# mLSTM core: numerators by channel tile in place of key tile, and three squares within the head

### What does this kernel compute?

```python
s_qk = jnp.einsum('bhte,bhse->bhts', q_, k_) * jnp.exp(dm - m_t[..., None])
num = (w_inter[..., None] * jnp.einsum('bhte,bhef->bhtf', q_, C)
       + jnp.einsum('bhts,bhsf->bhtf', s_qk, v_))
den = w_inter * jnp.einsum('bhte,bhe->bht', q_, n) + jnp.sum(s_qk, axis=-1)
h_out = num / jnp.maximum(jnp.abs(den), jnp.exp(-m_t))[..., None]
...
hh = rms_norm(hh.transpose(0, 2, 1, 3), out_gain.reshape(N_HEADS_C, HEAD_DIM_C))
...
y = (hh + skip * x_c) * jax.nn.silu(z)
return y @ w_out
```

### Which lines change?

On TensorE the loops are exchanged: for each channel tile the key tiles 0 to 2 are run, then the fp32 matmul of the last key tile, then the last low-part matmul, which now closes the sum of that channel tile and signals it. Within a key tile the order is high x high, low value x high, high value x low weight. Channel tile 0 waits for the high parts and low parts of each key tile separately, and for the product of the last key tile within its own run. On ScalarE the squares of channel tiles 0 to 2 move from the start of the next head to the end of their own; that of channel tile 3 stays.

```diff
-                    for j in range(PARTS):
-                        pe.wait_ge(ptl_ready, PARTS * h + j + 1)
-                        pth, ptl = PTH[:, PO[j]:PO[j + 1]], PTL[:, PO[j]:PO[j + 1]]
-                        keys = slice(j * P, j * P + P)
-                        for c in range(HT_):
-                            if h and j == 0:
-                                pe.wait_ge(num_read, HT_ * (h - 1) + c + 1)
+                    for c in range(HT_):
+                        if h:
+                            pe.wait_ge(num_read, HT_ * (h - 1) + c + 1)
+                        for j in range(PARTS):
+                            pth, ptl = PTH[:, PO[j]:PO[j + 1]], PTL[:, PO[j]:PO[j + 1]]
+                            keys = slice(j * P, j * P + P)
                             vh = VH[:, HT_ * h + c, keys]
+                            if c == 0:
+                                pe.wait_ge(pth_ready, PARTS * h + j + 1)
                             pe.matmul(PS[c][:, j * P:], vh, pth, start=(j == 0), stop=False)
-                            pe.matmul(PS[c][:, j * P:], vh, ptl, start=False, stop=False)
                             pe.matmul(PS[c][:, j * P:], VL[:, c, keys], pth, start=False, stop=False)
-                    read_out(pe, (h, "s", TT - 1))
-                    for c in range(HT_):
-                        pe.matmul(PS[c][:, T - P:], VLAST[:, c, :], WT[TT - 1], start=False,
-                                  stop=True).then_inc(num_done, 1)
+                            if c == 0 and j == PARTS - 1:
+                                read_out(pe, (h, "s", TT - 1))
+                            if j == PARTS - 1:
+                                pe.matmul(PS[c][:, T - P:], VLAST[:, c, :], WT[TT - 1], start=False, stop=False)
+                            if c == 0:
+                                pe.wait_ge(ptl_ready, PARTS * h + j + 1)
+                            last = pe.matmul(PS[c][:, j * P:], vh, ptl, start=False, stop=(j == PARTS - 1))
+                        last.then_inc(num_done, 1)
...
                 for h in range(HC):
-                    for c in range(HT_):
-                        square_numerator(h - 1, c)
+                    square_numerator(h - 1, 3)
                     read(h, "q", 0, Q[:, 0, :])
...
                     sum_high_part(h)
-                for c in range(HT_):
-                    square_numerator(HC - 1, c)
+                    for c in range(3):
+                        square_numerator(h, c)
+                square_numerator(HC - 1, 3)
                 denominator(HC - 1)
```

### What did one profiled run look like?

One profiled execution on the slowest core, in us unless ns is written; L12 is line 12 of the kernel. 1 busy time (PEld: TensorE's weight loads), 2 busy tenths in 40 slices (PEclk: granted clock), 3 DMA queues, 4 the chain that ended last, 5 costly groups with the idle time before them and its releaser, 6 DMA issues.

```text
span 1927.0 us, 27069 instructions
## 1 busy us (share of the span) xinstructions
PE 1921.3 (100%) x10752; PEld 1648.5 (86%) x10752; DVE 1345.7 (70%) x1819; ACT 937.6 (49%) x1430; POOL 501.3 (26%) x391
## 2 busy tenths in 40 slices
PE   9999999999999999999999999999999999999999
PEld 7899998877789999988999998877777888999997
DVE  7777776545578777767877876673457566877784
ACT  7444444435565444446444445543545355444542
POOL 1322222242222322223322222300014523222221
PEclk9999999999999999999999999999999999999999
DMA  6555563531236666534666663332300335666653
GB/s 212 158 165 164 169 177 101 178 132 55 86 119 182 178 171 172 153 121 139 189 165 165 189 172 107 99 99 88 98 18 17 99 110 151 191 174 174 171 154 101
DMA packets 114184, 268.04 MB, mean 139 GB/s; under 512 B 11012, under 2 KB 23556, under 8 KB 114060
## 3 DMA queue, kind: packets, MB, share of 16 engines
q1 hardware_dynamic: 94048, 227.95, 35.9%
q0 software_dynamic: 19856, 38.28, 11.7%
q10 hardware_dynamic: 156, 0.10, 0.0%
HBM read 261.55 MB, written 4.73 MB: 138 GB/s over the span
## 4 chain that ended last, share of the span: by engine, by line
PE 99%; DMA 0%; DVE 0%; ACT 0%; issue 0%
PE BANKS L605 12%; PE BANKS L607 11%; PE BANKS L606 11%; PE BANKS L690 10%; PE BANKS L679 7%; PE BANKS L682 7%; PE BANKS L681 7%; PE BANKS L749 6%; PE BANKS L750 6%; PE BANKS L751 6%; PE BANKS L694 5%; PE BANKS L1039 2%; PE BANKS L886 1%; PE BANKS L888 1%; PE BANKS L887 1%; PE BANKS L1030 1%
## 5 line engine op out<-in xcount | busy, mean ns | idle before, releaser
L1710 DVE TENSOR_TENSOR LO<-RING,HI 128x1024 fp32r<-128x1024 f32 (+2 forms) x204 | 219.9, 1078 | 44.8 <-ACT HI L1179 44.5
L605 PE MATMUL BANKS<-XHL,HI 128*128 128x512 f32 x624 | 244.9, 392 | 1.1 <-DVE LO L2224 1.1
L606 PE MATMUL BANKS<-XHL,HI 128*128 128x512 f32 x624 | 243.1, 390 | 0.0
L607 PE MATMUL BANKS<-XHL,LO 128*128 128x512 f32 x624 | 242.9, 389 | 0.0
L2290 POOL TENSOR_TENSOR HL<-TMP,HH 128x512 fp32r<-128x512 f32 x88 | 120.5, 1369 | 361.9 <-ACT HH L1198 361.9
L1192 ACT ACTIVATE TMP<-TMP 128x512 f32<-128x512 f32 x88 | 55.6, 632 | 294.6 <-DVE TMP L1739 294.6
L1179 ACT ACTIVATE HI<-RING 128x1024 fp32r<-128x1024 f32 (+2 forms) x204 | 178.6, 875 | 31.5 <-DMA RING<-down_dram 20.2
L2288 POOL TENSOR_TENSOR TMP<-TMP,RSTD 128x512 f32<-128x512 f32 x88 | 132.4, 1505 | 234.3 <-ACT TMP L1192 234.3
L749 PE MATMUL BANKS<-HH,DHI 128*128 128x512 f32 x488 | 190.7, 391 | 0.0
L750 PE MATMUL BANKS<-HL,DHI 128*128 128x512 f32 x488 | 190.6, 391 | 0.0
L751 PE MATMUL BANKS<-HH,DLO 128*128 128x512 f32 x488 | 189.8, 389 | 0.0
(11 more groups left out here) (257 smaller groups left out, 5005.4 us busy)
## 6 DMA issues: line engine op xcount, KB each, us to landing
RING<-gu_dram SPq DMA_DIRECT2D x174, 512.0 KB, 4.5
ASR<-gu_dram SPq DMA_DIRECT2D x146, 256.0 KB, 3.2
ASR<-gu_dram POOLq DMA_DIRECT2D x73, 512.0 KB, 6.7
DRAW<-down_dram SPq DMA_DIRECT2D x40, 512.0 KB, 4.2
RING<-oin_dram SPq DMA_DIRECT2D x32, 512.0 KB, 3.3
RING<-down_dram SPq DMA_DIRECT2D x32, 384.0 KB, 3.1
DRAW<-down_dram SPq DMA_DIRECT2D x24, 384.0 KB, 4.3
RING<-ein_dram SPq DMA_DIRECT2D x16, 512.0 KB, 3.4
```

What stands on the lines that cost most here:

```text
L605: pe.matmul(PS[bank][:], HI[j][:, c], hi(k), start=(n == 0), stop=False)
L606: pe.matmul(PS[bank][:], HI[j][:, c], lo(k), start=False, stop=False)
L607: last = pe.matmul(PS[bank][:], LO[j][:, c], hi(k), start=False, stop=(n == len(order) - 1))
L1710: dve.tensor_tensor(LO[j][:, cols], RAW[j][:, cols], HI[j][:, cols].bitcast(F32), ALU.subtract).then_inc(lo_ready, 1)
```

### How fast was the old version?

| what | value |
|---|---|
| time, median of 3 | 1928.46 us (1928.39 to 1928.59) |
| profiled execution | 1928.98 us, span 1927.0 us |
| granted TensorE clock, mean | 1.0 |
| busy: TensorE / VectorE / ScalarE / GpSimd | 100% / 70% / 49% / 26% |
| chain that ended last | 99% TensorE |

### What happened to the run time?

Change in run time: +0.13%.

| what | before | after |
|---|---|---|
| time, median of 20 | 1928.7 us | 1931.3 us (1930.64 to 1932.21) |
| ratio, 95% interval | | 1.0013 (1.0007 to 1.0019) |
| profiled span | 1927.0 us | 1929.3 us |
| mLSTM core, first query to first matmul of the output projection | 1397.89 to 1493.84: 95.95 us | 1397.88 to 1496.11: 98.23 us |
| heads 0, 1, 2, 3 | 23.50, 24.15, 24.14, 24.16 us | 23.35, 24.38, 25.24, 25.26 us |

What follows compares the result with a forecast made beforehand. The prediction took TensorE as the limit throughout, without idle time in the mLSTM core; 1.1 us of passages plus 2.0 us of waits made 3.1 us, giving 1931.5 us, range 1929.6 to 1933.0.

Steps and rivals of the forecast that it cites:

- passages from fp32 matmuls back to fp32r ones: TensorE, mLSTM numerators: five passages a head replace two, adding 3 x 0.09 x 4 heads = 1.1 us.
- waiting in channel tile 0: TensorE waits for VectorE's last-key-tile product: 0.1 us in head 1, 0.95 in heads 2 and 3, sum 2.0 us.
- 0.09 us for each passage from fp32 to fp32r: TensorE: first fp32r matmul after fp32 took 0.32 us until the next began, the second 0.23, so 0.09 a passage.
- The early squares are worth nothing: ScalarE's three earlier squares of a head feed work TensorE does not wait for, so nothing was counted.

### Why was the prediction right in time, with one of its two terms wrong?

The change ran the numerators of a head channel tile by channel tile, with the fp32 matmul of the last key tile inside each channel tile. The kernel went from 1928.7 to 1931.3 us, ratio 1.0013 (1.0007 to 1.0019), and the mLSTM core in it, from its first query to the first matmul of the output projection, from 95.95 to 98.23 us in the profiled executions. The forecast was 1931.5 us, from two terms on TensorE: 1.1 us for passages from fp32 matmuls back to fp32r ones (fp32r is the type of the split high and low parts), and 2.0 us of waiting in channel tile 0. The second term was right in mechanism and size; the first was wrong, and that the sum still came near is partly luck.

**The main cause: channel tile 0 waits for the end of VectorE's chain.** It needs the product of the last key tile 1.55 us after a head's first numerator; before the change that product was needed only after all fp32r matmuls, more than 6 us in. It is ready 1.59 us in for head 1, and 2.44 and 2.46 us in for heads 2 and 3 (in head 3 it ends at 1489.72, with the first numerator at 1487.26). TensorE, on which the time hangs throughout, started the fp32 matmul 0.10, 0.95 and 0.96 us late: 2.0 us, the predicted size. With channel tiles 0 and 1 interleaved so that the last key tile comes later, and all else as changed, the wait was gone, the core went back to 95.92 us (heads 1 to 3 72.54 us, 72.45 before and 74.88 with the change) and the kernel took 1929.05 us, ratio 1.0001 (0.9992 to 1.0010).

**Not in the prediction: a wait also lays the weight load bare.** Each of the three waits cost about 0.11 us more than the lateness, 0.33 in all, and as much behind a lateness of 0.10 us as behind one of 0.96. Undisturbed, the weight load of the fp32 matmul starts 0.12 us ahead of it here; after a wait both start together. Timeline of TensorE and of its weight loads (PEld) in the changed kernel, head 0 undisturbed and head 3 after the wait:

```profile
1414.90 0.31 PEld L1071 LDWEIGHTS BANKS<-TMP,VLAST 128*128 128x128 f32 x2
1415.02 0.39 PE L1071 MATMUL BANKS<-TMP,VLAST 128*128 128x128 f32 x2
...
1489.77 0.30 PEld L1071 LDWEIGHTS BANKS<-TMP,VLAST 128*128 128x128 f32 x2 [0.45 <-DVE TMP L2138]
1489.77 0.49 PE L1071 MATMUL BANKS<-TMP,VLAST 128*128 128x128 f32 x2 [0.24 <-DVE TMP L2138]
```

The Trainium skill, page "TensorE: Matmul & The Clock Gate", part 2, "What happens when you issue a matmul", says that weight loads are pulled ahead of running matmuls, so that the next weights load during the present one. The undisturbed pair agrees, with a lead of 0.12 us. That the lost lead is the cost is read from the starts: with a lead of 0.12, 0.03 and 0 us the step from the fp32 matmul to the next one took 0.14, 0.21 and 0.25 us. The middle case is head 1 of a run in which VectorE's scalings of two channel tiles of the head before stood behind the product: its matmul was not late at all.

**The step that failed: 0.09 us for each passage from fp32 to fp32r.** It was read from the first fp32r matmul behind a row of fp32 ones, whose successor started 0.32 us later and not 0.23. Over a whole stretch this 0.09 is no added cost: the record behind an fp32 matmul starts early by as much as its successor is late. An fp32 matmul and a 256-column fp32r one together take 0.34 to 0.35 us, whether the fp32 ones stand in a row or alone among fp32r ones. Head 0, whose numerators have no waits, shows it: its numerators and key sum took 7.73 us before (1413.66 to 1421.39) and 7.76 after (1413.47 to 1421.23), 0.03 us for three passages more. With the four fp32 matmuls back at the end of the head and only the wait kept, that stretch took 7.75 us and the core stayed at 98.22. The term was at most 0.1 us and not 1.1. That 3.1 us were forecast and 2.6 measured is partly luck: the bare weight loads, not forecast, made up 0.3 of the 1.0 that was too much.

In sum over the core: 2.0 of lateness, 0.33 of weight loads and 0.12 of the new order make 2.45 us. The core grew by 2.28, since in the profiled execution of the kernel before head 0 was 0.18 us longer ahead of its numerators, from a weight transfer for the output projection that ScalarE waited for.

**The early squares are worth nothing, as forecast.** ScalarE's program lists the squares in the same order before and after, the last lines of one head and the first of the next; only the signal for channel tiles 0 to 2 comes sooner. With the signals back at the end of the head the core did not change (98.22 against 98.23 us).

**Why heads 2 and 3 wait and head 1 hardly does.** VectorE's low part of key tile 1 took 0.55 us in head 1 and 1.33 in heads 2 and 3, beside GpSimd's 128x512 subtraction. With GpSimd's subtractions held back it took 0.55 and the lateness fell to 0.11, though the kernel stayed at 1931.15 us: the subtractions then slowed VectorE's skip additions, and TensorE waited 1.37 us for query evictions instead. So GpSimd's work makes the difference between the heads, about 0.85 us in each of heads 2 and 3. With two scalings of the head before put behind the product, the lateness was gone in all heads and the core back at 95.95 us (1929.13 us, ratio 1.0003, 0.9994 to 1.0012); in that run the low part also slipped in ahead of GpSimd's subtraction in heads 2 and 3 (0.56 us), so what the scalings alone are worth stays open.

### What carries over to other kernels?

Where one engine never idles, price a new order of its work first by what it needs earlier: list for each operand when it is ready and when the new order asks for it, counted from the same start. The differences gave 2.0 of the 2.45 us lost here, and a start cost for each wait most of the rest. A step between two starts prices a stretch of several instructions, not the single one in front; compare whole stretches that hold the same work. And work moved on a helper engine must be followed to where it lands: GpSimd's work, taken out of one collision, made another of the same price.

### What did the runs show of the hardware?

A wait on TensorE cost about 0.11 us more than its length here, whether it was 0.10 or 0.96 us long; the weight load, which leads the fp32 matmul by 0.12 us undisturbed, then starts with it. A lead cut to 0.03 us cost 0.07 us, with no matmul late.

VectorE's 128x384 subtraction took 0.55 us alone and 1.33 beside GpSimd's 128x512 one. In head 3 of the changed kernel GpSimd's ran from 1486.51 to 1487.78 and VectorE's record from 1486.86 to 1488.19: it ended 0.41 us after the other, as if most of it had run only then. The Trainium skill, page "SBUF — State Buffer", section "SBUF: two separate sides", describes the port pair that the two engines share as a lock: a VectorE instruction with two SBUF inputs and a GpSimd one that reads SBUF do not share it, one holds it to its end; this pair of records agrees. VectorE's 128x384 product, which reads one operand from PSUM, took its usual 0.55 us (1485.07 to 1485.62) beside another of GpSimd's subtractions (1484.57 to 1486.29).
